# Result rows of a mixture of experts: added into four sums per token in DRAM by the scatter, instead of stored as eight rows

## The diff under test

The scatter adds its rows to what lies in DRAM (`compute_op=ALU.add`) instead of storing them. `y_rows` holds four rows per token: row `2 * buffer + half`, so the two halves of an item and the two alternating buffers never add into the same row at once. The rows are zeroed by four transfers rather than eight. The index of a result row is worked out from the token's own index, which drops three of the table's columns per half, and four scans of VectorE that ranked a token's experts. At the end each tile loads its four rows in one transfer into a buffer of its own, without waiting for a buffer to come free; TensorE adds two of them and VectorE two.

```diff
--- before.py
+++ after.py
@@ -33,7 +33,8 @@
 CONV = 4
 NE = 64
 TOPK = 8
-BY_PE = 3
+BY_PE = 2
+SUMS = 4
 EARLY = 2
 NG = 8
 EG = NE // NG
...
@@ -137,7 +138,7 @@
 
         bank = [ctx.enter_context(nc.psum_tensor(f"bank{b}", [P, 512], F32)) for b in range(8)]
         u_rows = nc.dram_tensor("u_rows", [T, D], F32, kind="Internal").ap()
-        y_rows = nc.dram_tensor("y_rows", [T * TOPK, D], F32, kind="Internal").ap()
+        y_rows = nc.dram_tensor("y_rows", [T * SUMS, D], F32, kind="Internal").ap()
         vectors = nc.dram_tensor("vectors", [4, D], F32, kind="Internal").ap()
         by_block = nc.dram_tensor("by_block", [2, D], F32, kind="Internal").ap()
 
...
@@ -545,7 +543,7 @@
                             sp.dma_start(bd[lo:lo + 64, :, lo:lo + 64], halves[half]).then_inc(bd_in, 16)
                     for j, v in enumerate((lam_q1, lam_k1, lam_q2, lam_k2)):
                         sp.dma_start(lam_rows[:, j, :], v.partition_broadcast(P)).then_inc(rows_in, 16)
-                if kind in ("gr", "pr"):
+                if kind in ("gr", "pr") and b < SUMS // 2:
 
                     part = 2 * b + (kind == "pr")
                     sp.wait_ge(zeros_ready, 1)
@@ -660,19 +658,14 @@
                 sp.wait_ge(route_ready, 1)
                 sp.wait_ge(y_scattered[par], (pairs - 1) * 16)
             sp.wait_ge(route_ready, 1)
-            for n in range(2 * NT):
-                if n == 3:
+            for t in range(NT):
+                if t == 3:
 
                     sp.wait_ge(gu_half, pairs * 4)
                     sp.wait_ge(route_ready, 1)
-                if n >= 4:
-                    sp.wait_ge(rest_read, n - 3)
-                if n in (4, 6):
-                    sp.wait_ge(rows_summed, n // 2 - 1)
-                results = y_rows[n // 2 * P * TOPK:(n // 2 + 1) * P * TOPK, :].rearrange("(p k) d -> p k d", k=TOPK)
-                sp.dma_start(y_all[n % 4][:, :, :], results[:, n % 2 * TOPK // 2:(n % 2 + 1) * TOPK // 2, :]
-                             ).then_inc(y_in[n % 4], 16)
-                if n == 3:
+                sp.dma_start(y_all[t][:, :, :], y_rows[t * P * SUMS:(t + 1) * P * SUMS, :].rearrange("(p k) d -> p k d", k=SUMS)
+                             ).then_inc(y_in[t], 16)
+                if t == 1:
                     sp.dma_start(ln2g_row[:, :], ln2_g.partition_broadcast(P)).then_inc(ln2_in, 16)
                     sp.dma_start(ln2b_row[:, :], ln2_b.partition_broadcast(P)).then_inc(ln2_in, 16)
             for t in range(NT - 1):
...
@@ -777,10 +770,10 @@
                 projected = value_of(pool, item.n + 1)
                 pool.wait_ge(rows_stored, 16 * NT)
                 wait(pool, y_out, projected)
-                pool.reg_alu(last_result, last_result, T * TOPK - 1, ALU.min)
+                pool.reg_alu(last_result, last_result, T * SUMS - 1, ALU.min)
                 pool.indirect_dma_start(out=y_rows, in_=y_item[item.par][:, :], in_offset=None,
                                         out_offset=bass.IndirectOffsetOnAxis(ap=y_index[item.par][:, 0:1], axis=0),
-                                        bounds_check=last_result, oob_is_err=False
+                                        bounds_check=last_result, oob_is_err=False, compute_op=ALU.add
                                         ).then_inc(y_scattered[item.par], 16)
 
             def expert_columns(item):
@@ -1253,10 +1246,7 @@
             def sum_rows(t, half):
                 o, cols = sums(t, half)
                 for k in range(BY_PE):
-                    last = nc.tensor.matmul(o, ident[:, :], y_all[2 * t % 4][:, k, cols], start=(t < EARLY and k == 0),
-                                            stop=False)
-                if half:
-                    last.then_inc(rows_summed, 1)
+                    nc.tensor.matmul(o, ident[:, :], y_all[t][:, k, cols], start=(t < EARLY and k == 0), stop=False)
 
             def sum_last(t, half):
                 o, cols = sums(t, half)
@@ -1270,7 +1260,7 @@
             for t in range(NT):
                 if t == 3:
                     sum_shared(3)
-                pe.wait_ge(y_in[2 * t % 4], 16 * (2 * t // 4 + 1))
+                pe.wait_ge(y_in[t], 16)
                 for half in range(2):
                     sum_rows(t, half)
                 if t == 0:
...
@@ -2057,10 +2045,6 @@
             V.scalar_tensor_tensor(out=weight[:, :, :], in0=weight[:, :, :], scalar=ROUTED,
                                    in1=bcast(route_sum[:, 1, :], 2, NE), op0=ALU.mult, op1=ALU.mult).then_inc(weight_ready, 1)
 
-            for t in range(NT):
-                V.tensor_tensor_scan(out=table[:, t, :, 3], data0=ones_e, data1=chosen[:, t, :], initial=token_y[:, t:t + 1],
-                                     op0=ALU.mult, op1=ALU.add)
-
             dve.wait_ge(ranks, 1)
             key, items_of, used = (to_column[:, n, :] for n in range(3))
             single, single_to, spare, spare_to, many = (merge[:, n, :] for n in range(5))
...
@@ -2187,7 +2171,10 @@
             def result_out(item):
                 wait(dve, y_scattered[item.par], item.pair * 16)
                 wait(dve, kept_ready, item.n + 1)
-                V.tensor_scalar(y_index[item.par][:, :], kept[item.par][:, :], float(SKIP), None, ALU.add)
+                for h in range(2):
+                    rows = slice(h * HP, (h + 1) * HP)
+                    V.tensor_scalar(y_index[item.par][rows, :], kept[item.par][rows, :], float(SUMS),
+                                    float(SKIP * SUMS + 2 * item.par + h), ALU.mult, ALU.add)
                 wait(dve, y_done, item.n + 1)
                 for half in range(2):
                     cols = slice(half * 512, (half + 1) * 512)
@@ -2265,29 +2252,16 @@
                 last.then_inc(spot_ready, 1)
             result_out(last_item)
 
-            def add_first(t):
+            def add_rows(t):
 
                 rows = x1[:, t, :]
-                dve.wait_ge(y_in[2 * t % 4], 16 * (2 * t // 4 + 1))
-                if t < EARLY:
-                    last = V.tensor_tensor(rows, rows, y_all[2 * t % 4][:, BY_PE, :], ALU.add)
-                else:
-                    last = V.scalar_tensor_tensor(out=rows, in0=rows, scalar=ALPHA, in1=y_all[2 * t % 4][:, BY_PE, :],
-                                                  op0=ALU.mult, op1=ALU.add)
-                last.then_inc(rest_read, 1)
-                dve.wait_ge(rest_read, 2 * t + 1)
-
-            def add_rest(t, first, last_k):
-
-                rows = x1[:, t, :]
-                dve.wait_ge(y_in[2 * t % 4 + 1], 16 * (2 * t // 4 + 1))
-                for k in range(first, last_k):
-                    last = V.tensor_tensor(rows, rows, y_all[2 * t % 4 + 1][:, k, :], ALU.add)
-                    if k < TOPK // 2 - 1:
-                        link(last)
-                if last_k == TOPK // 2:
-                    last.then_inc(rest_read, 1)
-                    dve.wait_ge(rest_read, 2 * t + 2)
+                dve.wait_ge(y_in[t], 16)
+                for k in range(BY_PE, SUMS):
+                    if t >= EARLY and k == BY_PE:
+                        link(V.scalar_tensor_tensor(out=rows, in0=rows, scalar=ALPHA, in1=y_all[t][:, k, :], op0=ALU.mult,
+                                                    op1=ALU.add))
+                    else:
+                        link(V.tensor_tensor(rows, rows, y_all[t][:, k, :], ALU.add))
 
             def sum_in(t):
 
@@ -2339,14 +2313,11 @@
                     V.scalar_tensor_tensor(out=x1[:, t, cols], in0=x1[:, t, cols], scalar=rstd[:, t:t + 1],
                                            in1=ln2b_row[:, cols], op0=ALU.mult, op1=ALU.add).then_inc(out_ready, 1)
 
-            add_first(0)
-            add_rest(0, 0, TOPK // 2)
+            add_rows(0)
             for t in range(NT - 1):
                 sum_in(t)
-                add_first(t + 1)
-                add_rest(t + 1, 0, 2)
+                add_rows(t + 1)
                 variance(t)
-                add_rest(t + 1, 2, TOPK // 2)
                 if t < NT - 2:
                     norm_out(t)
             sum_in(NT - 1)
```

More of the change, by code:

```diff
@@ L56 @@
 SKIP = 4096
-COLUMNS = 7
+COLUMNS = 5
 PART = 16
@@ L240, in hybrid_block @@
         token_f = at("token_f", 5.75, [P, NT])
-        token_y = at("token_y", 5.78125, [P, NT])
         item_f = at("item_f", 5.8125, [P, 1])
@@ L266, in hybrid_block @@
         token_lo = at("token_lo", 200.5625, [P, NT])
-        hi_y = at("hi_y", 200.59375, [P, NT])
         rest = at("rest", 192, [P, NT, NE])
@@ L297, in hybrid_block @@
         shared_early = at("shared_early", 118, [P, FE, D])
-        y_all = [at(f"y_all{s}", 38 + 16 * s, [P, TOPK // 2, D]) for s in range(4)]
+        y_all = [at(f"y_all{s}", 38 + 16 * s, [P, SUMS, D]) for s in range(NT)]
         zeros = at("zeros", 170, [P, D])
@@ L365, in hybrid_block @@
         first_summed, sums_read = sem("first_summed"), sem("sums_read")
-        rows_summed, rest_read = sem("rows_summed"), sem("rest_read")
```

(22 more changed lines are left out.)

## The program it belongs to

```python
    _, eidx = lax.top_k(sel, TOP_K)
    w = jnp.take_along_axis(s, eidx, axis=-1)
    w = w / jnp.sum(w, axis=-1, keepdims=True) * ROUTED_SCALE
    gate = jnp.sum(jax.nn.one_hot(eidx, N_EXPERTS, dtype=jnp.float32) * w[..., None], axis=1)
...
        hg = jnp.einsum('nd,edf->nef', tk, we_gate).astype(jnp.float32)
        hu = jnp.einsum('nd,edf->nef', tk, we_up).astype(jnp.float32)
        act = (jax.nn.silu(hg) * hu * gk[..., None]).astype(tk.dtype)
        return jnp.einsum('nef,efd->nd', act, we_down).astype(jnp.float32)
...
    ffn = _moe(u, ...)
    x = _layer_norm(ALPHA * x.astype(jnp.float32) + g2[:, None, :] * ffn, ln2_g[l], ln2_b[l]).astype(dtype)
```

## The kernel as it stood

| what | before |
|---|---|
| time, median of 3 (range) | 1321.09 us (1320.7 to 1327.04) |
| profiled execution: its own time, its span | 1326.25 us, 1324.5 us |
| PE, DVE, ACT, POOL busy | 95%, 63%, 54%, 14% of the span |
| items of the mixture | from about 630 us to 1272 us |
| loads of result rows and last norms | from 1260.8 us to the end |
| DMA in all | 353.67 MB, mean 267 GB/s |
| largest parts of the chain that ended last | PE 61%, DMA 21%, DVE 10% |

### Profiler output for the unedited kernel

The page is one execution under the profiler, slowest core; times in us unless marked ns, Lnnn a source line. Parts: engine busy times, 40 slices in busy tenths (PEclk is TensorE's granted clock), DMA queues, the critical chain, the costliest instruction groups (busy, mean ns, idle before and its releaser), DMA issues.

```text
span 1324.5 us, 22288 instructions
## 1 busy us (share of the span) xinstructions
PE 1263.3 (95%) x6185; PEld 716.9 (54%) x6185; DVE 836.8 (63%) x1769; ACT 719.6 (54%) x956; POOL 191.3 (14%) x373
## 2 busy tenths in 40 slices
PE   2899999999999999989999999999899999999996
PEld 2778788877777788764433333333333333333332
DVE  6736778567888555897465555555455555555477
ACT  4346352334554433113577777777577777767811
POOL 1000000000110100122112221222122122212100
PEclk9899999999999999999999999999899999989998
DMA  8713436658932551365899999999999999999395
GB/s 326 235 64 95 156 130 222 222 194 221 274 108 64 186 212 70 130 212 186 299 329 366 356 370 392 370 365 389 389 371 384 392 372 367 396 380 362 110 382 231
DMA packets 138066, 353.67 MB, mean 267 GB/s; under 512 B 22527, under 2 KB 61560, under 8 KB 136995
## 3 DMA queue, kind: packets, MB, share of 16 engines
q1 hardware_dynamic: 119106, 303.05, 63.6%
q0 software_dynamic: 18912, 50.01, 10.6%
HBM read 326.08 MB, written 47.21 MB: 282 GB/s over the span
## 4 chain that ended last, share of the span: by engine, by line
PE 61%; DMA 21%; DVE 10%; issue 2%; ACT 2%; SPq 2%; POOL 0%; ACTq 0%; DVEq 0%
DMA gu<-in_we_up 16%; PE bank L1180 15%; PE bank L878 10%; PE bank L880 9%; PE bank L879 9%; PE bank L1204 6%; PE bank L1168 2%; DMA down<-in_we_down 2%; PE bank L1070 2%; PE bank L944 2%; DMA y_all<-y_rows 1%; DVE acc_first L1634 1%; PE bank L968 1%; SPq L620 1%; DVE x L2285 1%
## 5 line engine op out<-in xcount | busy, mean ns | idle before, releaser
L1180 PE MATMUL bank<-gu_use,x_t 128*64 128x512 f32 x1664 | 372.2, 600 | 0.0
L1180 PEld LDWEIGHTS bank<-gu_use,x_t 128*64 128x64 f32 x1664 | 115.7, 138 | 219.6 <-issue 219.5
L1515 ACT ACTIVATE gu_use<-gu 128x1024 f32 x208 | 203.6, 1067 | 14.9 <-DMA gu<-in_we_up 11.9
L1507 ACT ACTIVATE down_use<-down 128x2048 f32 x103 | 191.7, 1922 | 0.0
L1204 PE MATMUL bank<-down_use,act_t 128*64 128x512 f32 x832 | 187.4, 592 | 0.0
L878 PE MATMUL bank<-h_hi,w_lo 128*128 128x512 f32 x448 | 184.7, 412 | 1.8 <-DVE h_lo L1656 1.0
L880 PE MATMUL bank<-h_hi,w_hi 128*128 128x512 f32 x448 | 176.3, 393 | 0.0
L879 PE MATMUL bank<-h_lo,w_hi 128*128 128x512 f32 x448 | 176.0, 393 | 0.0
L2166 DVE COPY gu_use<-gu 128x1024 f32 x208 | 130.5, 690 | 35.5 <-DMA gu<-in_we_up 16.8
L1651 DVE TENSOR_TENSOR w_lo<-stream,w_hi 128x1024 fp32r<-128x1024 f32 x72 | 88.0, 1222 | 99.9 <-ACT w_hi L1294 99.8
L2131 DVE TENSOR_TENSOR pick<-slot_id,places 128x512 bf16<-128x512 f32 x53 | 36.7, 692 | 145.5 <-POOL columns L793 145.5
(11 more groups left out here) (323 smaller groups left out, 1681.6 us busy)
## 6 DMA issues: line engine op xcount, KB each, us to landing
gu<-in_we_gate SPq DMA_DIRECT2D x128, 512.0 KB, 6.3
gu<-in_we_up SPq DMA_DIRECT2D x128, 512.0 KB, 8.7
down<-in_we_down SPq DMA_DIRECT2D x64, 1024.0 KB, 9.2
stream<-in_w_in SPq DMA_DIRECT2D x28, 1024.0 KB, 7.9
ada_w<-in_w_ada POOLq DMA_DIRECT2D x8, 2048.0 KB, 9.5
y_rows<-zeros SPq DMA_DIRECT2D x8, 2048.0 KB, 17.0
y_all<-y_rows SPq DMA_DIRECT2D x8, 2048.0 KB, 16.8
ada_first<-in_w_ada SPq DMA_DIRECT2D x16, 512.0 KB, 10.5
```

Source lines behind the costliest of these rows:

```text
L1180: last = nc.tensor.matmul(bank[item.par][rows, :], x_t[:, k, rows], gu_use[h][:, :, k, :], start=(k == 0), stop=(k == KD - 1))
L1507: nc.scalar.activation(down_use[h][:, :, :], down[:, bass.ds(slot, 1), :, :].rearrange("p o k n -> p (o k) n"), ACT.Copy).then_inc(down_ta ...
L1515: last = nc.scalar.activation(gu_use[h][:, b, KD // 2:KD, :], gu[:, bass.ds(slot, 1), b, KD // 2:KD, :] .rearrange("p o k n -> p (o k) n") ...
```

## Measured

Change in run time: +2.2%.

| | before | after |
|---|---|---|
| time, median of 4 each (range) | 1321.61 us (1320.7 to 1327.04) | 1351.8 us (1348.3 to 1352.97) |
| ratio to before, 95% interval | 1 | 1.0215 (1.0182 to 1.0249) |
| profiled execution: its own time, its span | 1326.25, 1324.5 us | 1351.3, 1349.5 us |
| HBM read, written | 326.08, 47.21 MB | 317.69, 38.82 MB |
| GpSimd's scatter issue, each | 1005 ns | 1597 ns |

The change made the kernel slower by 30.2 us (medians), with 8.39 MB less read and 8.39 MB less written by the profile's own count (half of the result rows to load at the end, and half of them to zero). The two profiled spans differ by 25.0 us; the profiled execution of the kernel before lay 5 us above its median, which is why this difference is smaller.

A forecast was written before the change was run, and what follows sets the result against it. The prediction took full DMA engines to bound the item stage, with PE nearly as full. 1321 + 36 (adding scatters' extra reads) - 11 (10 at the end, 1 for zeroing and scans) = 1346 us, range 1306 to 1385.

The forecast's parts named there:

- The DMA engines as the bound: While the items run: DMA engines full, share 1.00 at 378 to 380 GB/s; DMA time added there moves the end.
- The size of the added time: Item stage: adding scatters also read their destination rows, some 15.6 MB, 41 us at 380 GB/s, taken as 36 us.
- the part that hides: Item stage: some of the 41 us hides where PE sets the pace, above all near the end, leaving 36 us.
- The gain of the end: After the last item: twelve matmuls per tile become eight, no load wait; 32.4 us instead of 42.5, minus 10.
- The start: Halved zeroing and dropped scans lie under PE's work or are short: minus 1 us.
- the other side: Item stage: destination read takes no engine time of its own, only the end changes: 1310 us; faster had chance 0.24.
- The worse case: Item stage: additions take over twice a store's time and the next gather queues behind them: 1375 us or more.

## Review

### Why the prediction was right

Predicted were 1346 us, range 1306 to 1385, with slower at 0.70; measured were 1351.8 us, ratio 1.0215 (1.0182 to 1.0249), 30.2 us more than the 1321.61 us of before. The range was wide: it holds even the 1308.82 us that the changed kernel took with a plain store. What speaks for the prediction is its mechanism and the size of its terms, as follows.

**The main cause.** A scatter that adds takes more of the DMA engines' time than one that stores, by an estimate below about twice as much, and while the items run those engines are full with expert weights, so the weights come later and PE waits for them. With only the add put into the kernel before, the item stage grew from 638.9 to 676.5 us and the kernel to 1364.47 us (ratio 1.0361, 1.0331 to 1.0391); with only the add taken out of the changed kernel it shrank from 676.7 to 635.1 us, and the kernel took 1308.82 us (0.9933, 0.9903 to 0.9963). In the traces before and after the change GpSimd's queue, for the same bytes and the same 48 scatters, takes 126.1 us of all 16 engines instead of 86.8 us. PE was idle for 27 us more in the item stage and needed 11 us more for the same matmuls, at a mean granted clock of 0.96 instead of 0.99; the prediction had no term for the clock.

**The DMA engines as the bound: right.** The prediction rested on a DMA share of 1.00 at 378 to 380 GB/s while the items run, although PE was nearly as full (167.84 of 170 us). After the change the share was the same, the rate 346 to 353 GB/s, and the waits of the weight copies for their loads went from 28.7 to 97.2 us. With 31.5 MB of weight loads left out of both kernels the item stage was 626.3 us with the add and 622.3 us without it: 4 us instead of 38, though the add took as much of the engines as before (44 us by GpSimd's queue over 570 us).

**The size of the added time: the bytes right, the part that hides too large.** The prediction took half of GpSimd's 31.32 MB as result rows, counted 15.6 MB once more as the read of the destination, which is 41 us at 380 GB/s, and let 5 us of it hide where PE sets the pace: 36 us. GpSimd's queue took 39.3 us more of the engines for 48 of the 50 scatters. The item stage grew by 37.8 us in the two traces, by 37.6 us when the add was put into the kernel before, and by 41.6 us between the changed kernel with a plain store and with the add. By the medians the add cost 43 us in the changed kernel (1308.82 and 1351.8 us) and 46 us in the kernel before (1318.31 and 1364.47 us). So little or nothing was hidden. That accounts for the 5 us by which the forecast of 25 us was short of the 30.2 measured, although the end gave 2 us more than forecast. That the profiled spans differ by 25.0 us, just the forecast, is luck: the traced execution of the kernel before was 5 us slower than its median.

**Why the add takes that engine time: open.** The Trainium skill's page "Collectives: The Full Stack", section "The bandwidth ceiling: the fold count and why AG ≠ RS ≠ AR", says of ReduceScatter, a collective measured there on four ranks, that it is slower than AllGather not by the addition but because the add needs two source reads, both on the same ring, which halves its rate (measured there 1.93). The scatters here agree in size: by an estimate that gives the 47 gathers half of the 86.8 us, 48 scatters went from 43.4 to 82.7 us, 1.9 times. No run here tells the read apart from a slower adder or from a wait for the memory; what is shown is the engine time, not what fills it.

**The gain of the end: right in kind, 2 us short.** Predicted were 10 us, from twelve matmuls per tile becoming eight and no wait for a load. With one load per tile into its own buffer, the end behind the last item's down projection took 41.8 us instead of 53.7, whether the scatter added or stored: 11.9 us. PE set its pace as forecast: 31.2 us from its first to its last matmul there, where 32.4 were counted.

**The start: not shown.** The halved zeroing and the four scans left out were put at 1 us, and the first item's matmuls started at 631.0 instead of 632.0 us. But over three traces each they started at 629.0 to 632.6 us with the old code in front of them and at 630.2 to 631.0 us with the new, so 1 us is not clear of the spread.

**The ways it could have gone otherwise.** The kernel would have been faster, near 1310 us, had the add been free for the engines: the changed kernel with a plain store took 1308.82 us, so that was the right price for the other side, but the add is not free. The worse case, gathers held up behind scatters, at 1375 us, did not occur: in the median a scatter landed after 9.8 us instead of 8.7, and a gather after 7.7 us instead of 7.9.

### What to carry to other kernels

An add in a transfer takes work off VectorE and TensorE and gives it to the DMA engines, here at about the price of moving the same bytes once more. Before using one, read the DMA share of the stage in which it will run: here it was 1.00, and adding some 15.6 MB of rows cost 38 to 42 us of the stage, while the fewer rows to load and add at the end gave back 12 us. A high PE share does not show who sets the pace: look at the DMA share and the copies' waits for their loads too. Here PE was idle for only 10.5 of 638.9 us before, yet with 31.5 MB fewer loads the same stage took 622.3 us.

### What the runs showed of the hardware that was not expected

- The profile's byte counts leave out what an adding transfer reads: the kernel before reads 326.08 MB with and without the add. Here it shows as a lower rate at the same full share (346 instead of 378 GB/s from 760 to 930 us), and as a queue's larger share for the same bytes. With the estimated 15.6 MB added to the 213.09 MB counted over 615 us, the rate is 372 GB/s, near the 370 GB/s of before over 575 us.
- GpSimd takes 1597 ns to issue a scatter that adds, 1005 ns for one that stores, for the same rows. Over 50 scatters that is 30 us of an engine that had room; in the runs with fewer weight loads only about 4 us, of this and all else, reached the item stage.
- A wait of PE costs more than its length: behind one of 7.45 us the granted clock was 0.59 for 5.2 us, and eight transposes took 1.97 us instead of 1.07. Over the item stage PE was busy for 11 us more with the same matmuls. No run shows what the stage would have taken had the clock stayed up.
